# The order of the passes in units of two output tiles: tile by tile instead of bank by bank

### What is the reference?

```python
def hybrid_layer(x, ...):                       # twice
    p = split_columns(rmsnorm(x, norm_g) @ w_in)
    ...                                         # mLSTM -> y_ml, GLA -> y_gla, attention -> y_dsa
    y = jnp.concatenate([y_ml, y_gla, y_dsa], axis=-1) @ w_out
    return x + y

def second_block(x, p, ...):                    # once
    h = rmsnorm_2(x, norm_mix[i])
    u = h @ w_in[i]
    ...                                         # y_a, y_b, each with a product by its own w_o
    merged = gates[:, :, 0] * y_a + gates[:, :, 1] * y_b
    x = x + merged @ w_out[i]
    h = rmsnorm_2(x, norm_ffn[i])
    x = x + jnp.square(jax.nn.relu(h @ w_ff1[i])) @ w_ff2[i]
    h = rmsnorm_2(x, norm_ple[i])
    x = x + jax.nn.sigmoid(h @ w_ple_gate[i]) * (p[i] @ w_ple_proj[i])
    return rmsnorm_2(x, norm_final)
```

### Which lines change?

A unit of two jobs gets the order that `by_tile` units have. Input tile by input tile, three passes go into the first job's bank and three into the second's. The number of matmuls, their operands, the turn at the half of a granule and the order in which the banks are emptied stay. Units of one or of four jobs keep their order. The first job of a unit now ends three matmuls ahead of the second instead of twelve, and the second begins three matmuls behind the first instead of twelve.

```diff
--- before.py
+++ after.py
@@ -248,7 +248,7 @@
                             pe.wait_ge(sem[name], value)
                     ops = [job["ops"](n, m.wh[:, split_of(g), :], m.wl[:, split_of(g), :]) for job in unit["jobs"]]
                     order = [(i, k) for i in range(len(ops)) for k in range(len(ops[i]))]
-                    if unit.get("by_tile"):
+                    if unit.get("by_tile") or len(ops) == 2:
                         order.sort(key=lambda x: (x[1], x[0]))
                     half = len(order) // 2 if len(ops) > 1 else len(order)
                     for at, (i, k) in enumerate(order):
```

### Where does the old version spend its time?

The page is one execution under the profiler, slowest core; times in us unless marked ns, Lnnn a source line. Parts: engine busy times, 40 slices in busy tenths (PEclk is TensorE's granted clock), DMA queues, the critical chain, the costliest instruction groups (busy, mean ns, idle before and its releaser), DMA issues. The chain is left out here.

```text
span 2540.6 us, 39550 instructions
## 1 busy us (share of the span) xinstructions
PE 2365.1 (93%) x16772; PEld 1869.5 (74%) x16772; DVE 1212.8 (48%) x1970; ACT 959.0 (38%) x1397; POOL 817.2 (32%) x364
## 2 busy tenths in 40 slices
PE   5999899998999999999989979998799999999997
PEld 3876577786778856777767758887476678888886
DVE  2255763433333558444341667774344466605524
ACT  3432145444244322454352244332435624212233
POOL 1342033233433412333234422221232244444442
PEclk8999899999999999999999989998899999999998
DMA  3221021221222201221122200000221123222222
GB/s 126 75 91 50 34 83 68 74 67 62 99 75 75 92 25 58 75 75 67 67 81 98 92 17 4 4 4 3 84 75 67 59 84 107 97 95 100 98 94 75
DMA packets 50139, 176.31 MB, mean 69 GB/s; under 512 B 5604, under 2 KB 6188, under 8 KB 49964
## 3 DMA queue, kind: packets, MB, share of 16 engines
q1 hardware_dynamic: 49404, 172.78, 19.4%
q10 hardware_dynamic: 560, 1.00, 0.1%
HBM read 171.65 MB, written 2.11 MB: 68 GB/s over the span
## 5 line engine op out<-in xcount | busy, mean ns | idle before, releaser
L334 POOL TENSOR_TENSOR w_low<-work,w_high 128x1024 fp32r<-128x1024 f32 x310 | 752.9, 2429 | 1448.3 <-ACT w_high L292 1448.3
L275 PE MATMUL ps<-x_high_tiles,w_high 128*128 128x512 f32 x1640 | 662.0, 404 | 33.2 <-ACT x_high_tiles L309 13.0
L275 PE MATMUL ps<-x_low_tiles,w_high 128*128 128x512 f32 x1640 | 644.7, 393 | 0.3 <-DVE x_low_tiles L358 0.3
L275 PE MATMUL ps<-x_high_tiles,w_low 128*128 128x512 f32 x1640 | 644.6, 393 | 0.0
L292 ACT ACTIVATE w_high<-work 128x1024 fp32r<-128x1024 f32 x310 | 327.8, 1057 | 714.7 <-PE ps L275 709.4
L275 PEld LDWEIGHTS ps<-x_high_tiles,w_high 128*128 128x128 f32 x1640 | 311.5, 190 | 132.6 <-issue 61.9
L275 PEld LDWEIGHTS ps<-x_low_tiles,w_high 128*128 128x128 f32 x1640 | 311.0, 190 | 69.8 <-DVE x_low_tiles L358 3.8
L275 PEld LDWEIGHTS ps<-x_high_tiles,w_low 128*128 128x128 f32 x1640 | 311.7, 190 | 66.7 <-issue 4.3
L275 PE MATMUL ps<-arena_parts,w_high 128*128 128x512 f32 x1088 | 345.1, 392 | 13.5 <-POOL w_low L334 5.4
L275 PEld LDWEIGHTS ps<-arena_parts,w_high 128*128 128x128 f32 x1088 | 205.0, 188 | 60.2 <-issue 8.4
L275 PE MATMUL ps<-arena_parts,w_low 128*128 128x512 f32 x544 | 212.4, 390 | 0.0
(11 more groups left out here) (411 smaller groups left out, 2872.0 us busy)
## 6 DMA issues: line engine op xcount, KB each, us to landing
work<-w_first SPq DMA_DIRECT2D x180, 512.0 KB, 3.6
work<-w_second SPq DMA_DIRECT2D x134, 512.0 KB, 3.6
xT_sb<-xT SPq DMA_DIRECT2D x8, 256.0 KB, 6.6
outT<-arena SPq DMA_DIRECT2D x8, 256.0 KB, 2.1
arena<-distance_bias SPq DMA_DIRECT2D x4, 256.0 KB, 3.5
small<-small SPq DMA_DIRECT2D x1, 819.5 KB, 4.3
arena<-consts SPq DMA_DIRECT2D x1, 544.0 KB, 3.9
base<-consts ACTq DMA_DIRECT2D x1, 512.0 KB, 5.7
```

The lines of the kernel that those rows point to most:

```text
L275: ins = pe.matmul(out, lhsT, rhs, start=(n == 0 and k == 0 and q == 0), stop=(n == unit["granules"] - 1 and k == len(ops[i]) - 1 and q == 2))
L334: pool.tensor_tensor(m.wl[:, split_of(g), :], m.raw[:, raw_of(g), :], m.wh[:, split_of(g), :].bitcast(F32), ALU.subtract).then_inc(sem["lo ...
```

### How fast was the old version?

| what | value |
|---|---|
| time, median of 3 runs | 2542.54 us |
| time of the profiled execution, and its span | 2542.45 us, 2540.6 us |
| TensorE matmul busy | 2365.1 us (93% of the span) |
| VectorE, ScalarE, GpSimd busy | 1212.8 us (48%), 959.0 us (38%), 817.2 us (32%) |
| TensorE idle before L275 (the passes), until ScalarE's high parts of x (L309) | 13.0 us, 2 times |
| the same, until GpSimd's low parts of the weights (L334) | 10.0 us, 10 times |
| the same, until VectorE has taken a bank by L416 | 1.6 us, 2 times |
| matmuls of 128x512 at L275, duration | median 389 ns |

### What was predicted before the run?

It took TensorE, busy for 93% of the span, as the bound. A 1.6 us loss at silu borders against a 0.5 to 1 us gain at stage starts summed to about +0.8 us: 2543.3 us, range 2538.5 to 2549 us.

### Did it help?

The edit hardly moved the run time (+0.24%).

The changed kernel took 2551.45 us (median; 2541.3 to 2553.83), and the kernel before, on the same chip, 2542.72 us (2537.88 to 2554.57). The ratio is 1.0024, with a 95% interval of 1.0012 to 1.0035, which is 3 to 9 us: a small loss, where no change worth the name was forecast. The profiled execution took 2553.83 us.

What follows compares the result with a forecast made beforehand.

Steps and rivals of the forecast that it cites:

- slower by over 0.2%: Whole kernel: the outcome of a time more than 0.2% above the kernel before, given a chance of 0.19.
- Alternating two banks does not slow the passes: TensorE in two-job units: the new order keeps the pace, with job starts still 0.23 us apart.
- With four banks or more, a whole unit lies between two uses of a bank, and nothing waits: Units with four banks or more: no bank is wanted before it is free, so no wait; only two-bank silu units reuse at once.
- Two of six silu borders lose 0.8 us each, 1.6 us in all: Three silu borders in each of two layers: two of six counted as waiting 0.8 us for a bank, at most 4.8 us.
- The first unit of a stage gains 0.5 to 1 us: Stage starts: the second job can begin while later input tiles are still being split, saving 0.5 us to 1 us.
- The strongest way to a slower end: Every silu border shows its wait and VectorE, getting both tiles at a unit's end, holds up side work: about 2549 us.

### Why the prediction's range held and its reason did not

It said 2543.3 us, no change to speak of, in a range of 2538.5 to 2549 us. The ratio of 1.0024 makes 2548.6 us of the 2542.54 us of before, inside the range at its upper end; the median of 2551.45 us lies above it. The rise by the ratio is 6.1 us where the sum had 0.8 us, and slower by over 0.2% had been given a chance of 0.19. That the range held is owed to its width: a term that it put at nothing made the loss, and the one that it counted as its loss made none.

The main cause of the loss is a border the prediction passed over. A convolution unit fills two banks that VectorE empties in four operations each, 3.1 us a bank. Behind the last one comes a unit of four jobs, which wants all four banks. Bank by bank, VectorE began on the first bank 2.5 us before the unit's end (212.52 against 215.04 us); tile by tile it begins 0.5 us before it (213.95 against 214.43 us), is done with the second 1.4 us too late, and TensorE waits for that in each of the two layers. With that one unit per layer put back the kernel took 2545.7 us, ratio 1.0010 to before, in place of 1.0024, and the 2.8 us of waits were gone. With that one unit per layer alone changed the ratio was 1.0016 (interval 1.0000 to 1.0032), 4.5 us when the runs are put at equal clock by the straight line of the last section, and the waits were 2.8 us. With all units put back that VectorE empties in several operations, the kernel was at 1.0007 (0.9992 to 1.0022), which the ratio can't tell from before.

Step by step:

- Alternating two banks does not slow the passes: right. They still start 0.23 us apart, across a change of bank too (606.06 to 606.29 us after), and the mean durations are 404 and 391 ns against 404 and 392 ns.
- With four banks or more, a whole unit lies between two uses of a bank, and nothing waits: this is the step that failed. It counted banks per unit of two jobs. A unit of four jobs uses all four banks within its first granule. So not a whole unit but only three jobs of twelve short matmuls, 4.5 us (214.43 to 218.93 us), lie between the last convolution unit and the next use of its second bank. The emptying that must fit is 6.2 us of VectorE, not 1.5 us.
- Two of six silu borders lose 0.8 us each, 1.6 us in all: mis-sized. Four of the six borders waited 0.81 us each, and the output product's wait, which had been there, grew from 0.81 to 0.92 us, 3.5 us more in all. But each of the four is followed by side work whose wait for VectorE is about 1.08 us shorter, 4.3 us in all: TensorE waits first for the bank and then less for the side result. The sum is 0.8 us back. With the silu units put back the waits of the side work returned, to 8.8 us, and the time did not fall.
- The first unit of a stage gains 0.5 to 1 us: mis-sized. The wait for the first input tile stays (13.0 us before, 13.1 us after), and only the 0.3 us of waits for later tiles are gone.
- The strongest way to a slower end had VectorE's several operations as a hold-up of side work. In kind that happened once, and it is the smaller part: side work waits 1.2 us for the shift of the third layer. Another 0.9 us come from the chain behind that layer's second branch, for which the next product waits as its input.

The new waits sum to 2.8 + 1.2 + 0.9 - 0.8 = 4.1 us, and the interval of the result is 3 to 9 us. At equal clock it is 4.9 to 6.4 us, by the group of runs of the kernel before that it is compared with, so a lower clock is not the cause of the loss. What lies between is not settled. In the two profiled executions, 11.4 us apart, TensorE's idle time grew by 6.3 us, 1.6 us of it in the wait of the next paragraph, and its busy time by 5.1 us. Part of the busy time is the clock's: from 225 to 245 us the granted clock is 0.91 before and 0.83 after, and TensorE falls 1.6 us further behind there. The convolution wait ahead of it is not shown to be the reason: the kernel with the last convolution unit put back has 0.83 there too, without the wait, and the one with that unit alone changed has 0.91, with it.

A wait that grew by 1.6 us, in the third layer's side work of the differential attention, is no part of the loss: it also came, at 2.30 us, with only the last convolution unit changed, far from it. In the three kernels in which it stayed at 0.69 us, the one before among them, the granted clock in the 12 us ahead of it was 0.86, in all others 1.00, so TensorE came later and waited less.

The Trainium skill, Perfetto Trace Analysis, section "Optimizing Tensor Performance", advises to rotate independent matmul groups through different PSUM banks, so that one is emptied while the next is computed. The trace bears this out from its other side: the same banks in the same rotation lost 1.4 us per layer as soon as both groups ended together.

### What carries over to other kernels?

The order in which the output tiles of a unit are finished is also the order in which the engine behind TensorE gets its work. Interleaving tiles brought nothing here, where weights and inputs are mostly there already, and it took away the head start of the first tile. What this costs is read at the borders where the next unit wants the same banks; it was largest here where a bank takes several operations and the next unit uses all banks. Count the banks that the next unit wants against the time to empty the last ones, not only the number of units between two uses.

### What did the runs show of the hardware?

Some of VectorE's operations take longer when they begin behind a GpSimd split of weights. Timelines after, of VectorE and then of GpSimd, behind the second branch:

```profile
2068.54 2.92 DVE L2555 TENSOR_TENSOR arena_parts<-arena,arena_parts 128x512 fp32r<-128x512 f32 x1
...
2073.28 0.69 DVE L2555 TENSOR_TENSOR arena_parts<-arena,arena_parts 128x512 fp32r<-128x512 f32 x1
```

```profile
2068.51 2.40 POOL L334 TENSOR_TENSOR w_low<-work,w_high 128x1024 fp32r<-128x1024 f32 x1 [3.04 <-ACT w_high L292]
```

The same operation takes 0.69 us alone and 2.92 us when GpSimd began 0.03 us ahead of it. The change moved VectorE's chains against these splits: the last step of the feed-forward product's chain went from a mean of 823 to 2808 ns, and the step ahead of it from 1645 to 684 ns. With 32 operations each that is +63.5 and -30.7 us, more than the 26 us by which VectorE's busy time rose, and TensorE did not wait for them. Which engine began first decides: in the trace after, all 32 of that last step begin while a split runs, and all 32 of the step ahead begin before one, overlap with it and still take 684 ns. The Trainium skill, SBUF — State Buffer, section "Who interferes with whom", says that a VectorE instruction with two SBUF inputs contends with a GpSimd instruction that reads SBUF, through a pair of ports that the two share and lock. The two rows agree.

A wait of TensorE can cost more than itself. With the tokens unit made to want the late banks first, it waited 2.67 us, and the matmuls behind it started 0.21 us apart at a granted clock of 0.54; behind the change's wait of 1.40 us they started 0.12 us apart, as ahead of it.

One kernel's runs spread over 8 to 19 us, and the granted clock goes along with it. The kernel before took 2537.74 us at a mean granted clock of 0.972 and 2554.31 us at 0.964. A straight line through the 124 timed runs whose clock is known, with a level of its own for each kernel and group, falls by 1.8 us per thousandth of the clock and leaves 2.0 us of scatter. So runs put at equal clock tell these kernels apart to about 1.5 us, where the medians do not. In a program that has TensorE busy for 93% of its span, a difference of 0.2% is read from the traces first and from the times second.
